# A decoder trunk on eight cores: the last norm's root on ScalarE, three stores of y, the FFN's squares added on GpSimd, and new order lists

**Trace summary.** The page is one execution under the profiler, slowest core; times in us unless marked ns, Lnnn a source line. Parts: engine busy times, 40 slices in busy tenths (PEclk is TensorE's granted clock), DMA queues, the critical chain, the costliest instruction groups (busy, mean ns, idle before and its releaser), DMA issues.

```text
span 677.5 us, 16235 instructions; the slowest of 8 cores (667.8 to 677.5 us)
## 1 busy us (share of the span) xinstructions
PE 605.7 (89%) x6270; PEld 580.7 (86%) x6270; DVE 513.8 (76%) x1273; ACT 416.4 (61%) x1077; POOL 94.7 (14%) x295
## 2 busy tenths in 40 slices
PE   1999998899999998988898599879999999999990
PEld 0889998898998887988888499879999999999990
DVE  4888689978998799999999888766766766445434
ACT  3899968678599767767565553545555555333320
POOL 0226307231031600502000300000000000000000
PEclk9999998989999999987979799979999999999995
DMA  7933514422013330321244631437555555554514
GB/s 238 276 114 125 141 48 125 126 74 56 2 25 98 85 112 2 62 83 34 62 126 122 170 100 37 152 98 185 168 176 196 178 187 185 186 198 145 186 36 63
DMA packets 49258, 80.99 MB, mean 120 GB/s; under 512 B 22998, under 2 KB 32278, under 8 KB 49052
## 3 DMA queue, kind: packets, MB, share of 16 engines
q1 hardware_dynamic: 49180, 79.94, 39.6%
HBM read 76.18 MB, written 3.75 MB: 118 GB/s over the span
## 4 chain that ended last, share of the span: by engine, by line
PE 52%; DVE 21%; ACT 7%; DMA 6%; POOL 5%; issue 5%; SPq 2%; DVEq 0%; POOLq 0%; ACTq 0%
PE bank L1262 15%; PE bank L1263 14%; PE bank L1264 14%; PE bank L1271 4%; DVE blk L1017 4%; DVE part L1016 4%; DVE y L910 3%; DMA gb<-g_dram 2%; DVE w_cut L899 1%; PE bank L1276 1%; PE bank L1559 1%; DVE R L1051 1%; DMA blk<-n_dram 1%; DVE xraw L949 1%; ACT xtok L652 1%
## 5 line engine op out<-in xcount | busy, mean ns | idle before, releaser
L1262 PE MATMUL bank<-xc,w_kv 128*128 128x256 f32 (+1 forms) x512 | 154.1, 301 | 2.5 <-ACT line L732 1.6
L1263 PE MATMUL bank<-xc,w_kv 128*128 128x256 f32 (+1 forms) x512 | 146.2, 286 | 0.0
L1264 PE MATMUL bank<-xc,w_kv 128*128 128x256 f32 (+1 forms) x512 | 145.9, 285 | 0.0
L639 ACT ACTIVATE w_cut<-w_raw 128x1024 fp32r<-128x1024 f32 x88 | 92.7, 1059 | 73.4 <-PE bank L1264 63.7
L899 DVE TENSOR_TENSOR w_cut<-w_raw,w_cut 128x1024 fp32r<-128x1024 f32 x88 | 106.4, 1221 | 40.7 <-ACT w_cut L639 40.6
L1262 PEld LDWEIGHTS bank<-xc,w_kv 128*128 128x128 f32 x512 | 98.9, 193 | 7.9 <-ACT line L732 2.6
L1263 PEld LDWEIGHTS bank<-xc,w_kv 128*128 128x128 f32 x512 | 99.2, 194 | 0.0
L1264 PEld LDWEIGHTS bank<-xc,w_kv 128*128 128x128 f32 x512 | 98.9, 193 | 0.0
L910 DVE SCALAR_TENSOR_TENSOR y<-line,taps,y 128x256 f32<-128x256 f32 x192 | 80.1, 486 | 3.7 <-ACT line L732 3.3
L1262 PE MATMUL bank<-z,w_cut 128*128 128x258 f32 x256 | 73.0, 285 | 0.0
L1262 PE MATMUL bank<-h,w_cut 128*128 128x258 f32 x256 | 72.9, 285 | 0.0
(11 more groups left out here) (293 smaller groups left out, 1379.9 us busy)
## 6 DMA issues: line engine op xcount, KB each, us to landing
w_raw<-in_w_up SPq DMA_DIRECT2D x32, 512.0 KB, 4.4
w_raw<-in_w_down SPq DMA_DIRECT2D x32, 512.0 KB, 3.7
xtok<-in_xt SPq DMA_DIRECT2D x16, 512.0 KB, 5.9
w_raw<-in_w_own SPq DMA_DIRECT2D x16, 512.0 KB, 4.9
xraw<-in_xg SPq DMA_DIRECT2D x7, 1024.0 KB, 7.9
gb<-g_dram SPq DMA_DIRECT2D x9, 512.0 KB, 4.1
y<-in_w_kv SPq DMA_DIRECT2D x8, 512.0 KB, 9.9
w_raw<-in_w_o SPq DMA_DIRECT2D x8, 512.0 KB, 5.2
```

The lines of the kernel that those rows point to most:

```text
L639: return act.activation(to, src, ACT.Copy)
L1262: pe.matmul(out, wt[:, 1, k, :], xt(0, k), start=k == 0 and n == 0, stop=False, skip_group_check=True)
L1263: pe.matmul(out, wt[:, 0, k, :], xt(1, k), start=False, stop=False, skip_group_check=True)
L1264: last = pe.matmul(out, wt[:, 0, k, :], xt(0, k), start=False, stop=k == KT - 1, skip_group_check=True)
```

**Timings so far.**

- median of 3 runs: 678.66 us (676.48 to 678.98)
- the profiled execution, its own time: 679.21 us
- span of its slowest core (4): 677.5 us
- spans of the 8 cores: 667.8 to 677.5 us
- mean granted TensorE clock, by core: 0.959 to 0.969
- busy share of PE, DVE, ACT, POOL: 89, 76, 61, 14 %
- chain that ended last: PE, DVE, ACT, DMA, POOL, issue: 52, 21, 7, 6, 5, 5 %

**Task.**

```python
def rmsnorm(x, g):
    xf = x.astype(jnp.float32)
    y = xf * lax.rsqrt(jnp.mean(xf * xf, axis=-1, keepdims=True) + EPS)
    return (y * g.astype(jnp.float32)).astype(x.dtype)

def ffn(h, w_up, w_down):
    return jnp.square(jax.nn.relu(h @ w_up)) @ w_down

# reference(), per layer, for the prompt (chunked) and the samples (recurrent)
yp, cp, Sp, _ = mixer(rmsnorm(xp, norm_mix_g[l]), conv0, S0p, *lp, chunked=True)
xp = xp + yp
xp = xp + ffn(rmsnorm(xp, norm_ffn_g[l]), w_up[l], w_down[l])
...
y_prompt = rmsnorm(xp, norm_f_g)
y_sample = rmsnorm(xs, norm_f_g)
```

**Change tried.** In the last norm VectorE's estimate and three Newton steps give way to ScalarE's square root, VectorE's reciprocal and one Newton step. GpSimd adds the squares of feature tiles 0 to 6 into one tile; TensorE sums that tile and tile 7's squares, in two matmuls with ones for a norm, where it made eight. ScalarE is given a small root behind the FFN's scale. y is laid out with partitions first and goes out in three stores (3, 3 and 2 feature tiles), where there were eight. x is packed to the width of the group in its buffer, the weights of the two gates arrive padded, several semaphores of the sample path become one counter, and the order lists of all engines are new.

```diff
+STORED = (0, 3, 6, 8)
...
+def newton(eng, own, r, m, tmp):
+    own.did(eng, eng.scalar_tensor_tensor(out=tmp, in0=r, scalar=-0.5, in1=r, op0=ALU.mult, op1=ALU.mult))
+    own.did(eng, eng.tensor_tensor(tmp, tmp, m, ALU.mult))
+    own.did(eng, eng.scalar_tensor_tensor(out=r, in0=tmp, scalar=1.5, in1=r, op0=ALU.add, op1=ALU.mult))
...
 ORDER: ACT
-        "down_sum": (382.01, 403.01, 421.01, 421.02, 428.01, 448.01, 455.01, 455.02),
+        "ffn_scale": (300.01,),
+        "down_sum": (388.01, 412.01, 427.01, 427.02, 428.01, 448.01, 450.01, 455.01),
+        "final_scale": (455.02,),
 ORDER: POOL
+        "own_lo": (251.01, 251.01, 253.01, 254.01, 256.01, 259.01, 262.01, 262.01),
+        "down_square": (412.01, 412.01, 427.01, 428.01, 429.01, 448.01, 451.01, 451.01),
 ORDER: PE
-        "own_lo": (249.01, 249.02, 257.01, 257.02, 260.01, 264.01, 266.01, 266.02),
-        "down_square": (387.01, 419.01, 426.01, 426.02, 455.01, 455.02, 455.03, 455.04),
+        "own_lo": (266.01, 266.01, 266.01, 266.01, 266.01, 266.01, 266.01, 266.01),
+        "down_square": (455.01, 455.01, 455.01, 455.01, 455.01, 455.01, 455.01, 455.01),
...
 SyncE
-            xraw = sb("xraw", [P, KT, XW], stack=kv)
+            xraw = sb("xraw", [P, KT * XW], stack=kv)
+        xr = lambda g: xraw[:, 0:KT * width(g)].rearrange("p (k t) -> p k t", k=KT)
-                        sp.dma_start(xraw[:, :, 0:width(g)], io["xo"] if g == G else io["xg"][g]).then_inc(sem("xraw_in"), 16)
+                        sp.dma_start(xr(g), io["xo"] if g == G else io["xg"][g]).then_inc(sem("xraw_in"), 16)
-                        d, = a
-                        sp.wait_ge(sem("y_made"), d + 1)
-                        sp.dma_start(io["y"][d], x1[:, d, :]).then_inc(sem("stored"), 16)
+                        end = a[0] + 1
+                        begin = STORED[STORED.index(end) - 1]
+                        sp.wait_ge(sem("y_made"), end)
+                        sp.dma_start(io["y"][:, begin:end, :], x1[:, begin:end, :]).then_inc(sem("stored"), 16)
 GpSimd
+                    elif kind in ("own_lo", "down_square") and 0 < a[0] < KT - 1:
+                        d, = a
+                        n = d + (KT if kind == "down_square" else 0)
+                        pool.wait_ge(sem("sq_made"), n + 1)
...
+                        pool.tensor_tensor(sq_part[:], sq[0][:] if d == 1 else sq_part[:], sq[d % 2][:], ALU.add).then_inc(sem("sq_added"), 1)
 ScalarE
+                    elif kind == "ffn_scale":
+                        act.wait_ge(sem("ffn_scaled"), 1)
+                        act.activation(root[:], ones[:, 0:1], ACT.Sqrt)
+                    elif kind == "final_scale":
+                        act.wait_ge(sem("f_ms_made"), 1)
+                        act.activation(f_rs[:], f_ms[:], ACT.Sqrt).then_inc(sem("rooted"), 1)
 VectorE
-                        dve.wait_ge(sem("sq_summed"), 2 * KT)
+                        dve.wait_ge(sem("sq_summed"), 2)
                         did(dve.tensor_scalar(f_ms[:], b_misc[:, 0:OW], 1.0 / D, EPS, ALU.mult, ALU.add))
-                        rsqrt(dve, own_d, f_rs[:], f_ms[:], f_rt[:], True)
+                        dve.sem_inc(sem("f_ms_made"), 1)
+                        dve.wait_ge(sem("rooted"), 1)
+                        did(dve.reciprocal(f_rs[:], f_rs[:]))
+                        newton(dve, own_d, f_rs[:], f_ms[:], f_rt[:])
 TensorE
-                    elif kind in ("own_lo", "down_square"):
+                    elif kind in ("own_lo", "down_square") and a[0] == KT - 1:
                         d, = a
...
-                        pe.matmul(b_misc[:, 0:OW], ones[:], sq[d % 2][:], start=d == 0, stop=d == KT - 1, skip_group_check=True).then_inc(sem("sq_summed"), 1)
+                        pe.matmul(b_misc[:, 0:OW], ones[:], sq_part[:], start=True, stop=False, skip_group_check=True)
+                        pe.wait_ge(sem("sq_made"), KT * (1 + second))
+                        pe.matmul(b_misc[:, 0:OW], ones[:], sq[d % 2][:], start=False, stop=True, skip_group_check=True).then_inc(sem("sq_summed"), 1)
```

More of the change, by code:

```diff
@@ L61 @@
 RAWS, CUTS = 4, 3
+STORED = (0, 3, 6, 8)
+OF_SAMPLE = {name: i + 1 for i, name in enumerate(("conv", "rows", "sq", "kq", "vb", "o", "oms", "dmask", "oa", "lo", "state"))}
 NKV = 2 * H
@@ L105, in rsqrt @@
         if fused:
-            own.did(eng, eng.scalar_tensor_tensor(out=tmp, in0=r, scalar=-0.5, in1=r, op0=ALU.mult, op1=ALU.mult))
-            own.did(eng, eng.tensor_tensor(tmp, tmp, m, ALU.mult))
-            own.did(eng, eng.scalar_tensor_tensor(out=r, in0=tmp, scalar=1.5, in1=r, op0=ALU.add, op1=ALU.mult))
+            newton(eng, own, r, m, tmp)
         else:
@@ L137 @@
-        "own_consts": (211.01,),
-        "sample_out": (250.01,),
-        "final": (455.01, 455.02, 455.03, 455.04, 455.05, 455.06, 455.07, 455.08),
+        "kv_lo": (-0.99,),
+        "kv_cut": (1.01, 3.01, 6.01, 6.01, 6.01, 6.01, 6.01),
+        "tok_load": (1.02, 10.01, 25.01, 51.01, 57.01, 88.01, 134.01),
+        "x_load": (7.01, 26.01, 41.01, 64.01, 90.01, 119.01, 144.02),
+        "decay_rows": (15.01, 31.01, 58.01, 85.01, 97.02, 130.01, 151.01, 191.01),
+        "scale_pairs": (41.02, 48.01, 91.01, 95.01, 132.01, 142.01, 173.01, 200.01),
@@ L140 @@
+        "blocks_in": (50.01, 97.01, 144.01, 175.01, 202.01),
+        "blocks_out": (81.01, 122.01, 167.01, 197.02, 215.01),
+        "squares": (140.01, 140.01, 140.01, 140.01, 140.01, 140.01, 140.01, 140.01),
+        "load": (175.03, 175.02, 173.02, 192.01, 187.01, 190.01, 197.01, 207.02, 203.01, 207.03, 209.01, 213.01, 223.04, 223.03,
[5 rows of a table added]
+        "own_consts": (207.01,),
+        "sample_out": (261.02,),
+        "final": (455.01, 455.01, 455.01, 455.01, 455.01, 455.02, 455.02, 455.03),
     },
@@ L141 @@
     "ACT": {
[L142 to L148, removed]
@@ L175 @@
-        "down_sum": (382.01, 403.01, 421.01, 421.02, 428.01, 448.01, 455.01, 455.02),
+        "squares": (-1, 8.01, 23.01, 31.02, 55.01, 79.01, 110.01, 139.02),
+        "kv_hi": (-0.99,),
+        "x_hi": (-0.98, -0.97, 21.01, 21.02, 36.01, 36.02, 51.01, 52.01, 88.03, 88.04, 105.01, 105.02, 136.01, 138.02, 165.02, 165.03),
+        "kv_cut": (-0.96, -0.94, 4.01, 4.02, 6.01, 13.01, 14.01),
+        "project_ab": (-0.95, 22.01, 40.02, 52.02, 88.01, 112.02, 139.01, 159.02),
+        "gate_exp": (0.01, 27.01, 44.01, 70.01, 92.02, 118.01, 144.02, 178.01),
@@ new lines @@
+        "evacuate": (3.01, 7.01, 10.01, 12.01, 16.01, 19.01, 20.01, 25.02, 26.01, 30.01, 35.01, 35.02, 41.01, 41.03, 46.01, 48.01,
[4 rows of a table added]
+        "decay_rows": (15.01, 31.03, 48.02, 83.02, 96.03, 129.02, 151.01, 185.01),
+        "silu": (18.01, 39.01, 40.01, 58.01, 64.01, 85.01, 89.02, 99.01, 115.01, 134.01, 134.02, 149.01, 163.01, 182.01, 182.02,
+            207.01),
+        "key_squares": (25.01, 40.03, 67.01, 90.01, 116.01, 135.02, 164.01, 183.01),
+        "key_sums": (31.01, 41.02, 75.01, 91.01, 117.01, 138.01, 165.01, 196.01),
@@ new lines @@
+        "pair_exp": (32.01, 42.01, 81.02, 91.02, 121.01, 138.03, 167.01, 197.05),
+        "turn_v": (64.02, 81.01, 109.02, 117.02, 123.01, 141.01, 148.01, 160.01, 176.01, 187.02, 197.02, 203.03, 207.05, 215.02,
+            225.02, 227.05),
+        "turn_k": (66.01, 94.01, 112.01, 120.01, 131.03, 143.03, 154.01, 167.02, 177.01, 192.01, 199.01, 206.01, 212.05, 217.02,
[4 rows of a table added]
+        "solve": (90.03, 97.01, 116.02, 130.02, 137.02, 144.01, 165.04, 174.01, 191.01, 197.01, 203.04, 206.02, 214.01, 226.02, 227.04,
+            236.02),
@@ new lines @@
+        "cut": (184.02, 189.01, 190.01, 196.02, 197.04, 200.01, 206.04, 210.01, 212.04, 215.03, 215.04, 219.02, 226.03, 227.02, 227.03,
[5 rows of a table added]
+        "own_evacuate": (195.01, 200.03, 201.01, 203.01, 206.03, 212.02, 212.03, 215.01, 219.01, 222.01, 227.01, 228.01, 231.01,
+            233.01, 237.02, 239.01),
+        "own_silu": (207.03,),
+        "turn_q": (207.06, 209.01),
+        "own_decay": (212.01,),
+        "turn_b": (217.01, 223.01),
+        "sample_rows": (226.01,),
+        "sample_delta": (231.02,),
@@ new lines @@
+        "read_out": (231.03, 237.01),
+        "gate_b": (235.01, 236.01),
+        "gate_out": (239.02, 239.04),
+        "sample_out": (239.05,),
+        "own_sum": (250.01, 250.02, 251.01, 253.01, 256.01, 259.01, 262.01, 264.01),
+        "square_relu": (267.01, 270.01, 273.01, 276.01, 279.01, 282.01, 285.01, 288.01, 291.01, 295.01, 298.03, 301.02, 303.01, 306.01,
+            310.01, 313.01, 315.01, 318.01, 322.01, 324.01, 327.01, 331.01, 334.01, 336.01, 339.01, 342.01, 345.01, 348.01, 351.01,
+            355.01, 357.01, 364.01),
@@ L176 @@
+        "z_cut": (270.02, 273.02, 274.01, 278.01, 284.01, 284.02, 288.02, 289.01, 298.01, 298.02, 301.01, 304.01, 304.02, 307.01,
+            311.01, 315.02, 316.01, 322.02, 323.01, 327.02, 331.02, 336.02, 336.03, 340.01, 342.02, 343.01, 351.02, 351.03, 355.02,
+            356.01, 358.01, 365.01),
```

(118 more changed lines are left out.)

177 lines of the change are left out of this document (40 added, 137 removed), and 43 rows, old and new, of the table ORDER.

**Predicted.** TensorE was taken as the bound where the change removes work, with a serial tail: 678.7 - 4.3 (sums) - 0.7 (root) - 2.7 (stores) - 0.5 (loads of x) = 670.5 us, range 663.5 to 676.5.

**Effect.** The kernel now needs 1.2% less time.

| | before | after |
|---|---|---|
| median, same chip | 678.82 us (676.48 to 680.36, 4 runs) | 670.33 us (669.57 to 672.29, 4 runs) |
| ratio, 95% interval | | 0.9882 (0.9846 to 0.9919) |
| the profiled execution, its own time | 679.21 us | 669.57 us |
| span of its slowest core | 677.5 us (core 4) | 667.5 us (core 5) |
| mean granted TensorE clock, by core | 0.959 to 0.969 | 0.972 to 0.981 |

A forecast was written before the change was run, and what follows sets the result against it.

The forecast's parts named there:

- Ten sums at 0.43 us: In TensorE's saturated stretch: 10 of 16 sums of squares leave its queue, 0.43 us each, gaining 4.3 us.
- The root: In the serial tail, from mean squares to first output product: 4.95 us becomes 4.2, a gain of 0.7.
- The stores: At the kernel's end, 8.2 us of stores: three with 3 KB pieces land last near 5 us, gaining 2.7.
- The packed loads of x: At the first loads of x: packing them may bring 0.5 us.
- The new lists: In the first 444 us: new order lists move waits both ways, taken as no net effect.
- The way to the other side: Before the stream: new lists lengthen TensorE's waits, 12 us more over the delta stages, 682.5 us; slower has chance 0.05.

**Why the prediction came out right, and where its parts did not.**

The main cause of the 8.5 us: TensorE bounds w_o, w_up and w_down, and ten of the sixteen sums of squares left its queue there. From 480 to 660 us it was busy for 179.84 of 180 us before. With all sums put back on TensorE, w_o took 27.25 us and w_down 93.4 instead of 25.45 and 91.6, and w_up 0.25 less: 3.35 us. With the new sums in the old lists the same stretches got 4.0 us shorter than before. The tail is serial and got 2.65 us shorter, 0.79 by the root and 1.86 by the stores. The new order lists brought w_o forward by 2.45 us and gave 1.1 back behind it, 1.35 in all, and the packed loads of x account for 0.5 at most: 4.0 + 2.65 + 1.35 + 0.5 = 8.5 us.

These sizes are read from the stretches of the traces. In the kernel's time each part alone is hardly clear of noise: with the old lists put back it was 0.9909 of the kernel before (0.988 to 0.9939), with the sums on TensorE 0.9903 (0.9879 to 0.9927), with eight stores 0.9904 (0.9872 to 0.9937), and the whole change has 0.9882 (0.9846 to 0.9919). All these intervals overlap.

The forecast was 678.7 - 4.3 - 0.7 - 2.7 - 0.5 = 670.5 us, and 670.33 was measured. The total is better than its terms, and that it came within 0.2 us is in part luck:

- **Ten sums at 0.43 us, 4.3 us.** That each sum taken out of TensorE's full queue shortens the kernel by its own 0.43 us held in w_down: there four sums left and the stretch is 1.8 us shorter, and w_up, from which none left, is no shorter. In w_o six left, worth 2.6 at that price; 1.55 to 1.8 came. With the old lists put back w_o was 24.8, 2.2 us less than before, so part of it was given back to the new lists' order in that stretch, and 0.4 us never came.
- **The root, 0.7 us.** Measured 0.79 (4.95 to 4.16). ScalarE's root with both hand-overs took 656.75 - 656.21 = 0.54 us between VectorE's operations, 0.6 was put in, and the reciprocal 1.77, as in the row of the earlier one.
- **The stores, 2.7 us.** Too large for most cores (8.41 to 6.55, 1.9 us), too small for the ones that end last (11.45 to 7.55, 3.9 us). The 8.2 us of the sum were read on core 4, from the end of the last product, and core 4 was one of two neighbours that stored at the same time; cores apart from their neighbours needed 3 us less. Pieces of 3096 bytes matter most in that case: with three stores in pieces of 1032 bytes, neighbours within 0.5 us took 10.7 us, against 7.4 to 8.2 with long pieces; cores apart took 6.9 to 7.4 against 6.0 to 6.7. The Trainium skill's page "DMA: Bandwidth & Descriptors", section "Why small descriptors are slow (HBM only)", names a fixed overhead of about three bus cycles for a packet as one of two mechanisms behind the price of short descriptors. As an estimate by that page, 1032 bytes would pay 9% and 3096 bytes 3%, some 0.3 us for the 1.06 MB of a core. That is under half of the 0.7 us of the cores that store alone, and a tenth of the 3 us of neighbours that store together; what makes those 3 us stays open.
- **The packed loads of x, 0.5 us.** Not seen: the first product starts at 18.35 us before, 18.65 with old lists and packed loads, 19.1 after. With the old lists put back and these loads kept, w_o began 0.5 us earlier than before, which is the most they can have brought.
- **The new lists, no net effect.** This is the step that failed. They moved w_o's start from 443.2 to 440.25 us, and with the old lists put back it was 442.7 again; less the 1.1 us behind it, the net effect is about 1.35 us. What they changed ahead of w_o is TensorE's clock: in the kernel before, on core 4, TensorE was busy for 3.0 to 3.5 of 5 us at two places near 112 and 132 us, and ran at 0.79 and 0.76 of full clock right after, means of stretches with both 1.2 and 2.4 GHz; after the change, on core 5, it was never under 3.9 busy from 105 to 145 us, and kept 1.00. From 16 to 432 us TensorE lost 15.7 us of full clock (time by the missing share of the clock) before and 7.7 after, in the mean of the cores. The Trainium skill's page "TensorE: Matmul & The Clock Gate", section "HAM oscillation — how this bites in real kernels", describes such a pattern: waits put TensorE back to its lower clock, and the work behind them starts slow. The trace before agrees, with waits of 2.0 and 2.2 us ahead of the two drops. It is not so each time: with the old lists put back, core 7 had the same wait of 2.0 us and kept 1.00. That the clock brought w_o forward is argued; no run changed it alone. The drops stood in the page before: in its clock line these two are the slices of 8 at 102 to 119 and 136 to 152 us, and deeper ones of 7 follow from 305 us on. The forecast did not ask which waits stood ahead of them.
- **The way to the other side**, new waits of 12 us before w_o, did not come (TensorE was idle for 37.7 us on that way, 35.4 before). The lists did bring one new wait, later and smaller: the store of the sample's state was issued 2.4 us before w_up instead of 15 us, and on four cores the first squared ReLU waited 2.3 to 3.4 us for it. There w_up took 94.4 to 95.5 us, elsewhere 93.2 to 93.5.

The term of the lists (0 for 1.35, too low) and those of the sums (4.3 for 3.35 to 4.0), the stores (2.7 for 1.9) and the loads (0.5 for at most 0.5) cancelled.

**What to carry to other kernels.**

An operation in the queue of a saturated engine is worth up to its start-to-start time when it moves to an idle engine: four sums paid 1.8 us of 1.7 here, six others 1.55 to 2.2 of 2.6. It is to be checked in the same stretch, not in the total. When a schedule is worked out anew, look for each dip of the granted clock and the short waits ahead of it: idle time that comes in one piece can cost twice, once as idle and once as slow clock behind it, though it did not on every core. Read a tail on all cores before a number is taken from the slowest: it may be slow because a neighbour does the same at the same moment.

**What the runs showed of the hardware that was not expected.**

- Neighbouring cores that store together delay one another by 3 us for 1.06 MB each in pieces of 1032 bytes (eight stores, tails of 11.1 and 11.45 us against 7.8 to 8.5 in the same execution), by 1 to 2 us in pieces of 3096 bytes (7.4 to 8.2 against 6.0 to 6.7). Cores 1 and 2, which are no such pair, did not delay one another 0.2 us apart.
- A 256 KB store issued while 512 KB weight loads run takes 6.3 to 9.8 us to land. On core 5 the six loads issued around it landed in 6.3 us in the median, against 4.5 over all of w_up.
- GpSimd's addition of two 128x258 tiles takes 0.74 us or about twice that (1.38 to 1.49), both within w_o on core 5; the cause was not sought.
- TensorE's granted clock stood at 0.81 to 0.83 for most of w_up on four cores in one set of runs, with the engine busy without a gap (53.00 of 53 us). It made a product 305 ns long instead of 282 and the kernel 10 us longer, with the change and without it. The Trainium skill's page "TensorE: Matmul & The Clock Gate", section "Seeing it yourself", names such a state: a current limiter that takes a die to 13/16 of the clock once three of its cores run dense matmuls, and holds it while the load lasts. The 0.81 agrees with 13/16. The rest does not: w_down right behind, as dense (91.00 of 91 us busy), ran at 0.99 there, and in the first profile of the changed kernel w_up ran at 1.00 on eight busy cores. That the limiter was the cause no run here shows.
